# Moving ten modulation weight tiles between stages of a two-layer diffusion backbone, and one norm behind the first tile of its SwiGLU block

### What does this kernel compute?

```python
def modulation(cvec, w, b):
    m = jax.nn.silu(cvec) @ w + b
    return m.reshape(cvec.shape[0], N_SUB, 3, D_MODEL)
def sub_in(x, g, m, sidx):
    shift, scale = m[:, sidx, 0], m[:, sidx, 1]
    return rmsnorm(x, g[sidx]) * (1 + scale[:, None, :]) + shift[:, None, :]
def swiglu(h, w_gu, w_down):
    gt, up = jnp.split(h @ w_gu, 2, axis=-1)
    return (jax.nn.silu(gt) * up) @ w_down
# per layer i (g, m of that layer), for prompt and sample tokens:
#   x = x + 0.5 * gate(m, 0) * swiglu(sub_in(x, g, m, 0), ...)
#   x = x +       gate(m, 1) * mixer(sub_in(x, g, m, 1))
#   x = x + 0.5 * gate(m, 2) * swiglu(sub_in(x, g, m, 2), ...)
# at the end rmsnorm(x, final_g); recurrent states, keys and values are outputs too
```

### What was edited?

Modulation tiles 20 to 47 were taken by the recurrent steps 1, 3, 5 and 7, seven in each. Now these steps take six each, tiles 20 to 43. The third SwiGLU block takes tiles 44 to 71: 22 along its first 44 tiles as before, then one behind each of the first six groups of the down projection, where there were two. In the second SwiGLU block TensorE sums all the remaining squares behind the first tile, not part behind the first and part behind the second, and ScalarE computes the SiLU of the first tile before the second half's root, not after it; VectorE's and ScalarE's passes over the second half follow one tile later.

```diff
-        MOD_FFN = {0: (8, 11, 1), 2: (48, 22, 2)}
+        MOD_FFN = {0: (8, 11, 1), 2: (44, 22, 6)}
-        MOD_AT_LRU = [20, 20, 27, 27, 34, 34, 41, 41, 48]
+        MOD_AT_LRU = [20, 20, 26, 26, 32, 32, 38, 38, 44]
@@ pe_ffn(f)
-            left = {0: [[]], 1: [[2, 3, 4, 5], [6, 7]], 2: [[7]], 3: [[6, 7]]}[f]
+            left = {0: [[]], 1: [[2, 3, 4, 5, 6, 7]], 2: [[7]], 3: [[6, 7]]}[f]
@@ act_norm
-        def act_norm(s, lead):
+        def act_norm(s, lead, whole_norm=True):
...
-            act_rstd(s, 1)
+            if whole_norm:
+                act_rstd(s, 1)
@@ act_ffn(f)
+            k0 = 1 if f == 1 else 0
             for k in range(2 * FC):
-                for dc in [range(4), range(4, 6), range(6, 8)][k] if k < 3 else ():
+                for dc in [range(4), range(4, 6), range(6, 8)][k - k0] if k0 <= k < k0 + 3 else ():
                     act_apply(s, 1, dc)
...
                 ACT.activation(out=sg[k % 4][:], in_=p[:], func=AF.Silu).then_inc(silu_at[f], 1)
+                if k0 == 1 and k == 0:
+                    act_rstd(s, 1)
@@ act_lru
-            act_norm(s + 1, 2)
+
+            act_norm(s + 1, 2, False)
@@ dve_ffn(f)
-            for dc in range(4):
-                dve_xn(s, 1, dc)
+            k0 = 1 if f == 1 else 0
+            if k0 == 0:
+                for dc in range(4):
+                    dve_xn(s, 1, dc)
...
-                if k < 2:
-                    dve_xn(s, 1, 2 * k + 4)
-                    dve_xn(s, 1, 2 * k + 5)
+
+                for dc in ([range(4)] * k0 + [range(4, 6), range(6, 8)])[k] if k < 2 + k0 else ():
+                    dve_xn(s, 1, dc)
```

### What did one profiled run look like?

How to read it: one execution, slowest core, us unless ns; L and a number is a source line. 1 busy time by engine, 2 the same in 40 slices (tenths; PEclk the granted TensorE clock), 3 DMA queues, 4 the chain that set the end, 5 groups by cost and what they waited for, 6 DMA issues and landing times.

```text
span 1439.6 us, 21362 instructions; the slowest of 8 cores (1428.7 to 1439.6 us)
## 1 busy us (share of the span) xinstructions
PE 1301.0 (90%) x7702; PEld 645.0 (45%) x7702; DVE 534.6 (37%) x893; ACT 544.7 (38%) x718; POOL 119.9 (8%) x229
## 2 busy tenths in 40 slices
PE   3799999956676989999999999999799999999996
PEld 2344444422232434444444444455566644444443
DVE  2411121346888631211322321157655453112133
ACT  3611111359887531111332112143688754111122
POOL 2111100001111100000001111110000010000000
PEclk9899999987775999999999999999999999999998
DMA  8999870215889965552246997840200245462002
GB/s 185 169 171 157 142 120 9 37 30 77 126 125 151 167 121 89 101 93 42 45 74 113 167 168 131 139 71 26 60 2 11 50 75 104 82 109 43 1 15 103
DMA packets 41661, 133.13 MB, mean 92 GB/s; under 512 B 7704, under 2 KB 10960, under 8 KB 41432
## 3 DMA queue, kind: packets, MB, share of 16 engines
q0 software_dynamic: 33168, 119.81, 51.0%
q1 hardware_dynamic: 7664, 11.73, 2.5%
q10 hardware_dynamic: 728, 0.23, 0.1%
HBM read 245.22 MB, written 6.32 MB: 175 GB/s over the span
## 4 chain that ended last, share of the span: by engine, by line
PE 80%; DMA 6%; ACT 5%; DVE 4%; issue 3%; POOL 0%; DVEq 0%; SPq 0%; ACTq 0%; POOLq 0%
PE pss L527 41%; PE pss L560 20%; DMA s_unit<-mod_w 4%; PE pss L623 3%; PE pss L738 3%; PE pss L880 2%; PE pss L905 2%; PE pss L836 2%; ACT s_hT L1022 2%; PE pss L672 1%; PE pss L502 1%; DVE s_xn L1351 1%; PE pss L469 1%; DMA s_xtok<-xin 1%; DMA s_unit<-lru_w_in 1%
## 5 line engine op out<-in xcount | busy, mean ns | idle before, releaser
L527 PE MATMUL pss<-s_hT,s_unit 128*128 128x512 bf16 x2816 | 618.2, 381 | 9.7 <-ACT s_sg L1067 4.4
L527 PEld LDWEIGHTS pss<-s_hT,s_unit 128*128 128x128 bf16 x2816 | 274.7, 98 | 341.1 <-issue 18.2
L560 PE MATMUL pss<-s_act,s_unit 128*128 128x512 bf16 x1408 | 313.5, 379 | 0.0
L1417 DVE TENSOR_TENSOR s_act<-s_sg,pss 128x512 bf16<-128x512 f32 x176 | 120.6, 687 | 466.1 <-PE pss L527 440.9
L1067 ACT ACTIVATE s_sg<-pss 128x512 f32<-128x512 f32 x176 | 104.4, 596 | 455.2 <-PE pss L527 454.7
L560 PEld LDWEIGHTS pss<-s_act,s_unit 128*128 128x128 bf16 x1408 | 137.5, 98 | 163.2
L1004 ACT ACTIVATE s_sq<-s_xT 128x512 bf16<-128x512 f32 x104 | 63.7, 627 | 281.9 <-DVE s_xT L1368 273.9
L1368 DVE SCALAR_TENSOR_TENSOR s_xT<-pss,s_coefg,s_xT 128x512 f32<-128x512 f32 x96 | 70.8, 749 | 237.5 <-PE pss L560 212.7
L1204 ACT ACTIVATE s_PT<-pss,s_maskb 128x1024 bf16<-128x1024 f32 x96 | 103.2, 1112 | 27.0 <-PE pss L880 27.0
L1848 POOL DMA_DIRECT2D s_unit<-ffn_w_gu x88 | 46.8, 540 | 517.4 <-PE pss L527 218.9
L623 PE MATMUL pss<-s_hT,s_unit 128*128 128x512 bf16 x256 | 68.8, 435 | 10.4 <-ACT s_hT L1022 7.4
(11 more groups left out here) (159 smaller groups left out, 830.8 us busy)
## 6 DMA issues: line engine op xcount, KB each, us to landing
s_unit<-ffn_w_gu POOLq DMA_DIRECT2D x88, 512.0 KB, 9.4
s_unit<-mod_w POOLq DMA_DIRECT2D x72, 512.0 KB, 12.1
s_unit<-ffn_w_down POOLq DMA_DIRECT2D x32, 704.0 KB, 7.8
s_xtok<-xin SPq DMA_DIRECT2D x8, 512.0 KB, 11.6
s_unit<-lru_w_in POOLq DMA_DIRECT2D x16, 256.0 KB, 6.6
y<-s_ytok SPq DMA_DIRECT2D x8, 512.0 KB, 2.6
s_unit<-att_w_qkv POOLq DMA_DIRECT2D x6, 512.0 KB, 15.6
s_unit<-lru_w_out POOLq DMA_DIRECT2D x4, 512.0 KB, 9.1
```

The lines of the kernel that those rows point to most:

```text
L527: mm = PE.matmul(ps[b][:], sv[:, dc, g, :], hT[:, dc, half(tt)], start=(dc == 0), stop=(dc == DC - 1))
L560: mm = PE.matmul(ps[b][:], sv[:, fc, :], act[tt][:, fc, :], start=(fc == 0), stop=(fc == FC - 1))
L1417: DVE.tensor_tensor(out=act[tt][:, j, :], in0=sg[k % 4][:], in1=p[:], op=ALU.mult).then_inc(prod_at[f], 1)
```

### How long did it take before?

| | before |
|---|---|
| time, median of 3 runs | 1441.56 us |
| lowest of them | 1439.23 us |
| the profiled execution's own time | 1440.63 us |
| its span (slowest core) | 1439.6 us |
| the eight cores' spans | 1428.7 to 1439.6 us |
| PE (TensorE matmul) busy | 1301.0 us, 90% |
| ACT (ScalarE) busy | 544.7 us, 38% |
| DVE (VectorE) busy | 534.6 us, 37% |
| mean granted TensorE clock | 0.947 to 0.954 of full |
| chain that ended last | PE 80%, DMA 6%, ACT 5%, DVE 4%, issue 3% |
| of that chain, loads of `mod_w` | 4% |

### What was predicted before the run?

Bounds: ScalarE's chain alternating with weight loads in the recurrent stretch, the first SiLU in the second SwiGLU block, TensorE in the third's down projection. 7.8 + 1.0 - 1.6 = 7 us, 1441.6 to 1434.5 us, range 1426 to 1442.

### What happened to the run time?

Faster: a run takes 0.52% less time than it did.

| | before | after |
|---|---|---|
| time, median | 1440.39 us | 1432.01 us |
| lowest | 1438.97 us | 1429.96 us |
| ratio, 95% interval | | 0.9948 [0.9929, 0.9968] |
| span of the profiled execution, slowest core | 1439.6 us | 1430.6 us |
| spans of the eight cores | 1428.7 to 1439.6 us | 1427.1 to 1430.6 us |

The ratio is 7.5 us off 1440.39 us (interval 4.6 to 10.2 us): clear of the noise, and far within 2%. An execution far above the others (1667.8 us, one of the four before) counts in the medians and is left out of the ratios, so the medians here lie 8.4 us apart and the ratio gives 7.5 us. The slowest core gained 9.0 us in span, the mean of the cores 5.8 us (1434.1 to 1428.3 us): the cores also ended closer together.

The account below looks back on a forecast made before the run.

Parts of the forecast that it names:

- The rival, that less traffic helped: Recurrent stretch, buffer-choice run: too many queued bytes are the cause; stretch stays 160 to 165 us; no chance given.
- The recurrent stretch: Input-projection loads and output projection: waits not hidden behind ScalarE go, 2.3 + 1.5 + 0.5 + 3.5 = 7.8 us gained.
- three pairs of steps: Recurrent steps: uncovered load waits saved, 0.5 us in the first, 2.3 us at 388.26 us, 1.5 us in the later.
- the last: Before the output projection: 5.54 us wait shrinks as its first tile lands earlier; last scan caps gain at 3.5 us.
- The second pair's term: Recurrent step around 388.26 us: about 1.4 us before the gate matmuls plus 0.9 us before the input projection, 2.3 us.
- The norm behind the first tile: Start of second SwiGLU block: 4.42 us idle goes, squares wait about 0.9 us, second half hardly sooner; net 1 us gained.
- The four tiles in the third block's down projection: Third SwiGLU block's down projection: four added tiles cost 0.4 us each, 1.6 us in all; loads have time to land.
- the strongest way to the other side: Recurrent waits only move to ScalarE and four tiles delay down-projection and attention weights: about 1446 us; no separate chance given.

### Why was the prediction right, term by term?

The time was forecast at 1434.5 us, 7 us less than before, and came to 1432.0 us, 7.5 us less by the ratio (0.9948, interval 0.9929 to 0.9968).

**The main cause.** In the recurrent stretch the seventh modulation tile of a step could only be loaded once an earlier tile of the same step was consumed, and the next load of another matrix was assigned to the seventh's buffer. So two loads of 6.1 and 6.5 us stood in series in the chain, and the queue, which is in order, ran late behind them: on the mean of the cores the load behind the seventh tile was issued 15 to 18 us after a step's gate matmuls. With six tiles a step it is issued after 9 to 11 us. Two runs show it: the tile move alone took 1432.85 us against 1439.79 us (ratio 0.9954), and a kernel with all seven tiles left in place, the same instructions and the same loads, that only picks the buffer that is free first, took 1433.70 us (0.9959) and issued that load after 9 to 10 us. Doing both brought no more (0.9965). The rival, that less traffic helped, can account for little: with all the traffic in place the recurrent stretch lost 3.7 of its 162.8 us on the mean, with the move alone 4.1 us.

**The recurrent stretch, forecast as 0.5 + 2.3 + 1.5 us for three pairs of steps and 3.5 us at the end, 7.8 us in all.** On the slowest core it was 0.7, 3.0, 1.2 and 2.5 us, 7.4 us. The forecast read these terms off as what ScalarE's chain left uncovered of some 24 us of waiting for loads, and that held: the waits for loads on that core went from 24.1 to 2.4 us, ScalarE was busy 33.4 us of each pair of steps in both, and TensorE's waits for ScalarE's copy rose from 11.0 to 30.2 us. The term that was mis-sized most is the last. I let the first output-projection tile come early enough for the last scan to be the cap at 3.5 us; a later tile of that projection still cost 2.4 us of waiting, the scan 1.1 us, and the gain was 2.5 us. The second pair's term was 0.7 us too small. The last term is also the one that the other cores bear out least (1.0 us on the mean of the cores; on four of them the scan was the cap, with waits of 4.9 to 5.0 us for it).

**What the sum could not see.** It was read from one core, the slowest. The mean of the eight cores gained only 4.4 us in that stretch (162.8 to 158.4 us): before, four cores took 163 to 165 us and four 160 to 161 us; afterwards all took 157 to 160 us. The time is that of the slowest core, so the forecast fitted it, but not because each core gained 7.8 us. Nothing in the sum had asked what the other cores would do, so part of the close fit is luck.

**The norm behind the first tile, forecast as 1 us.** The steps were as told: the idle time ahead of the first SiLU (4.42 us) went, the sums of squares waited 0.2 us where I had put 0.9, and the normalised second half came 3.0 us late for the sixth tile. The slowest core gained 1.2 us, the mean of the cores 1.9 us; the edit alone brought 2.0 us (0.9986, interval 0.9977 to 0.9995). The sum left out TensorE's clock. Before, the granted clock was 0.85 over the 23 us around the wait of 4.42 us; with the edit a wait of 3.0 us remains, behind which the clock fell on some cores (0.64 over the next 6 us) and stayed at 1.00 on others; with the edit alone the first part of the block took 160.05 us on a core of the first kind and 157.17 us on one of the second. The two clocks are 1.2 and 2.4 GHz. The Trainium skill's page "TensorE: Matmul & The Clock Gate" says under "What's actually happening" that "the default state is throttled, and activity releases the throttle"; the traces agree as far as such a fall after a wait shows it.

**The four tiles in the third block's down projection, forecast as 0.4 us each, 1.6 us.** Exactly that: 57.55 to 59.14 us on the mean of the cores, and the groups with a tile behind them took 5.37 us as the two of before did. That the loads behind them would be late, the strongest way to the other side, did not happen: TensorE waited for none of them.

**Not settled.** Of the slowest core's 9.0 us, 1.1 us came before the change acts and 0.9 us after the third block; neither was tested. The first shrinks to 0.3 us on the mean of the cores and may be a difference between two executions. The second may belong to the move: from the first keys to the end the mean was 481.1 to 481.4 us in the three kernels with the tiles in their old places and 480.5 to 480.8 us in the three with them moved; why is open. The norm edit on top of the other choice of buffers, without the move and its 1.6 us, was not run.

### What carries over to other kernels?

A pool of buffers that hands out the one with the earliest last use needs last uses that are finer than a step: ties let the next load inherit the buffer that is freed last, and in an in-order queue all loads behind it wait too. When many waits for loads stand in a stretch, look for two loads in series through one buffer, and subtract what another engine's chain covers, before counting any of them as gain: here 24 us of waiting were worth 7 us on the slowest core, and 22 us on the mean of the cores were worth 4 us. The Trainium skill's page "DMA: Bandwidth & Descriptors" says under "Rules for kernel authors" to "issue the DMA early, do compute, wait on its semaphore late"; this case's trace agrees, and shows what it takes: the load was next in the queue for 6.8 us before its buffer came free, and then took another 6.51 us, at whose end TensorE stood waiting.

### What did the hardware show that was not expected?

The same wait of 3.0 to 3.1 us at the same instruction was followed by a fall of TensorE's granted clock on one core and by none on another in the same execution (1437.2 and 1427.7 us of span), and the block behind it took 2.9 us longer where it fell. Such a wait came on all eight cores of that execution; five lost clock to it and three did not.

And the eight cores, with the same program, differed by 10.9 us in span while the chain went through loads, and by 3.5 us once it went through ScalarE. In 17 timed executions of the kernel before the difference was 8.0 to 12.5 us, with the tile move alone 2.7 to 3.9 us, and with the buffer that is free first 5.0 to 8.4 us. Why the cores differ is not shown.
